# The end of the last expert and the final norm of an encoder block, rearranged over the engines

### What does this kernel compute?

```python
def rms_norm(x, g):
    xf = x.astype(F32)
    y = xf * lax.rsqrt(jnp.mean(xf * xf, axis=-1, keepdims=True) + EPS)
    return (y * g.astype(F32)).astype(x.dtype)
...
        hid = jax.nn.silu(jnp.einsum("td,edf->tef", tb, w_gate)) * jnp.einsum("td,edf->tef", tb, w_up)
        return jnp.einsum("tef,efd->td", hid * cb[..., None].astype(hid.dtype), w_down)
...
        x = x + hier_moe(h, w_group[layer], b_group[layer], w_router[layer], b_router[layer],
                         w_exp_gate[layer], w_exp_up[layer], w_exp_down[layer])
    return rms_norm(x, g_final)
```

### Which lines change?

For the last expert, the first half of the `down` result (bank 5) is signalled on its own, as soon as its last matmuls are done, and is copied and scattered without a wait for the second half. Its four scatter pairs go into eight different banks, so no scatter waits for an addition. They come in another order: first the left halves of both token tiles, then the right ones. ScalarE squares each 128x512 block as soon as it is added, in place of one long square on ScalarE and one on VectorE. GpSimd multiplies the left halves of `x_sb` by `g_final` while the rest is still being added. At the end ScalarE scales the left halves (a copy with a scale, 128x1024), and VectorE does both multiplications of the right halves in one operation. ScalarE's square root table is asked for before the last results come. The branch for overfull experts (more than 64 tokens) is moved behind the copies or the additions; with these inputs it is not taken. The diff, cut:

```diff
+LAST_PAIRS = [(0, 0, (7, 3)), (1, 0, (0, 1)), (0, 1, (2, 4)), (1, 1, (5, 6))]
...
-        junk = [at(2 * SLOT, D), at(3 * SLOT, D)]
+        junk, x_scaled = at(2 * SLOT, 512), at(3 * SLOT, TT, D // 2)
...
             for t in range(TT):
-                for u in range(2):
-                    sp.wait_ge(fin_dve, FINAL_ROWS - 3 + 2 * t + u)
+                for u, ready in enumerate((left_out, right_out)):
+                    sp.wait_ge(ready, t + 1)
                     c = slice(1024 * u, 1024 * u + 1024)
                     sp.dma_start(out[0].rearrange("(t p) d -> p t d", p=P)[:, t, c], x_sb[:, t, c]).then_inc(stored, 16)
...
-                    down_part(piece("down", X, k), k).then_inc(weights_used, 1)
...
-            def down_part(w, k):
+                    down_part(piece("down", X, k), k, X == NE - 1 and k == 3).then_inc(weights_used, 1)
+
+            def down_part(w, k, signal=False):
                 for jj in range(2):
                     for g in range(2):
                         j = 2 * jj + g
                         last = mm(bank(5 + jj)[64 * g:64 * g + 64, :], hid[:, k, :], w[:, 512 * j:512 * j + 512],
                                   start=(k == 0), stop=(k == 3))
+                    if signal and jj == 0:
+                        last.then_inc(last_y, 1)
                 return last
 
             def scatter(X, pair, e=None):
...
@@ -1106,8 +1107,17 @@
                 if not last_one:
                     gate_and_up(X + 1, 0)
                 down(X)
-            for pair in range(4):
-                scatter(NE - 1, pair)
+            pe.wait_ge(ws_ready, NE // 2)
+            pe.wait_ge(gather_read, 2 * NE)
+            pe.wait_ge(added, 8 * (NE - 1))
+            for t, jj, pair_banks in LAST_PAIRS:
+                pe.wait_ge(y_low_in, 2 * NE - 1 + jj)
+                for i, y in enumerate((rows_high, rows_low)):
+                    for g in range(2):
+                        rows = slice(64 * g, 64 * g + 64)
+                        last = mm(bank(pair_banks[g]), ws[rows, (NE - 1) % 2, t, :], y[rows, jj, :], start=(i == 0), stop=(i == 1))
+                        if i:
+                            last.then_inc(scatter_done, 1)
             pe.wait_ge(route_dve, ROUTE_FLAG)
             with pe.If(pe.value_load(over_i[0:1, 0:1], min_val=0, max_val=1) > 0):
                 with pe.Fori(NE, ROUNDS * NE) as n:
...
@@ -1318,23 +1328,39 @@
                 if X % 2 == 0:
                     act.wait_ge(ws_turned, X // 2 + 1)
                     act_(ws.rearrange("p e t n -> p (e t n)"), bank(0), ACT.Copy).then_inc(ws_ready, 1)
-                copy_y(X, used_by("down", X, 3))
+                if X < NE - 1:
+                    copy_y(X, used_by("down", X, 3))
             act.wait_ge(route_dve, ROUTE_FLAG)
-            with act.If(act.value_load(over_i[0:1, 0:1], min_val=0, max_val=1) > 0):
+            act_over = act.value_load(over_i[0:1, 0:1], min_val=0, max_val=1)
+            act_(nlam, one_c, ACT.Sqrt)
+            act.wait_ge(scatter_done, 8 * (NE - 1))
+            act.wait_ge(last_y, 1)
+            act_(rows_high[:, 0, :], bank(5), ACT.Copy).then_inc(y_high_in, 1)
+            act.wait_ge(weights_used, used_by("down", NE - 1, 3))
+            act_(rows_high[:, 1, :], bank(6), ACT.Copy).then_inc(y_high_in, 1)
+            with act.If(act_over > 0):
                 with act.Fori(NE, ROUNDS * NE) as n:
                     act.wait_ge(ws_turned, n - NE // 2 + 1)
                     act_(ws[:, 0].rearrange("p t n -> p (t n)"), bank(3)[:, 0:T], ACT.Copy).then_inc(ws_ready, 1)
                     copy_part(n)
                     silu(n)
                     copy_y(n, 8 * n + 8)
-
-            act_(nlam, one_c, ACT.Sqrt)
-            act.wait_ge(added, 8 * NE)
+                act.wait_ge(added, 8 * ROUNDS * NE)
+
+            n = 8 * (NE - 1)
+            for t, jj, _ in LAST_PAIRS:
+                for g in range(2):
+                    n += 1
+                    act.wait_ge(added, n)
+                    k = 2 * jj + g
+                    act_(junk, x_sb[:, t, NB * k:NB * k + NB], ACT.Square, accum_out=ss_part[:, t, k:k + 1]).then_inc(squared, 1)
+                    act.wait_ge(squared, n - 8 * (NE - 1))
             act.wait_ge(fin_dve, 1)
-            act_(junk[0], x_sb[:, 0, :], ACT.Square, accum_out=fin_ss[:, 0:1]).then_inc(fin_act, 1)
-            act.wait_ge(fin_act, 1)
+            act_(fin_ss, fin_ss, ACT.Sqrt, bias=eps_c[:, 0:1], scale=1.0 / D).then_inc(fin_root, 1)
             act.wait_ge(fin_dve, 2)
-            act_(fin_ss, fin_ss, ACT.Sqrt, bias=eps_c[:, 0:1], scale=1.0 / D).then_inc(fin_act, 1)
+            for t in range(TT):
+                act.wait_ge(x_scaled_in, 2 * t + 2)
+                act_(x_sb[:, t, 0:D // 2], x_scaled[:, t, :], ACT.Copy, scale=fin_ss[:, t:t + 1]).then_inc(left_out, 1)
 
 
         @block.gpsimd
...
@@ -1392,6 +1418,15 @@
             for k in range(4):
                 pool.wait_ge(merge_dve, 4 * k + 4)
                 tt_(gate(0, k), gate(0, k), gate(1, k), ALU.add).then_inc(merge_pool, 1)
+
+            pool.wait_ge(route_dve, ROUTE_FLAG)
+            with pool.If(pool.value_load(over_i[0:1, 0:1], min_val=0, max_val=1) > 0):
+                pool.wait_ge(added, 8 * ROUNDS * NE)
+            pool.wait_ge(final_in, 16)
+            for k in range(4):
+                t, c = k // 2, slice(NB * (k % 2), NB * (k % 2) + NB)
+                pool.wait_ge(added, 8 * (NE - 1) + k + 1)
+                tt_(x_scaled[:, t, c], x_sb[:, t, c], g_last[:, c], ALU.mult).then_inc(x_scaled_in, 1)
 
 
         @block.vector
...
@@ -1843,9 +1878,15 @@
                     dve.wait_ge(gathered, 4 * n + 4)
                     picks(n + 1, slice(2 * n + 2, 2 * n + 4), 2)
                 lower_y(X)
-            for pair in range(4):
-                add_scattered(NE - 1, pair, slice(NE - 1, NE))
-            with dve.If(dve.value_load(over_i[0:1, 0:1], min_val=0, max_val=1) > 0):
+            dve_over = dve.value_load(over_i[0:1, 0:1], min_val=0, max_val=1)
+            n = 8 * (NE - 1)
+            for t, jj, pair_banks in LAST_PAIRS:
+                for g in range(2):
+                    dve.wait_ge(scatter_done, n + 1)
...
@@ -1858,20 +1899,16 @@
                     lower_y(n)
                     for pair in range(4):
                         add_scattered(n, pair, bass.ds(n, 1))
-                dve.wait_ge(final_in, 32)
-
-            fline = Line(dve, fin_dve)
-            fline(V.memset(over_f, 0.0))
-            fline(V.tensor_tensor_reduce(out=junk[1], in0=x_sb[:, 1, :], in1=x_sb[:, 1, :],
-                                         scale=1.0, scalar=0.0, op0=ALU.mult, op1=ALU.add, accum_out=fin_ss[:, 1:2]))
-            dve.wait_ge(fin_act, 2)
-            fline(V.reciprocal(fin_ss, fin_ss))
+
+            dve.wait_ge(squared, 8)
+            V.tensor_reduce(fin_ss, ss_part, AX.X, ALU.add).then_inc(fin_dve, 1)
+            dve.wait_ge(fin_root, 1)
+            V.reciprocal(fin_ss, fin_ss).then_inc(fin_dve, 1)
+            dve.wait_ge(fin_dve, 2)
             dve.wait_ge(final_in, 16)
+            c = slice(D // 2, D)
             for t in range(TT):
-                for u in range(2):
-                    c = slice(1024 * u, 1024 * u + 1024)
-                    fline(stt_(x_sb[:, t, c], x_sb[:, t, c], fin_ss[:, t:t + 1], g_last[:, c], ALU.mult, ALU.mult))
-            assert fline.n == FINAL_ROWS
+                stt_(x_sb[:, t, c], x_sb[:, t, c], fin_ss[:, t:t + 1], g_last[:, c], ALU.mult, ALU.mult).then_inc(right_out, 1)
 
 
 _INS = ["x", "g_mix", "w_in", "conv_w", "a_log", "dt_bias", "gdn_norm_w", "diff_lambda", "diff_norm_w",
```

More of the change, by code:

```diff
@@ L92 @@
 LG_COPIED, GROUP_MAX, TOP_TWO, MASK_READY, RANK_READ, ROUTE_FLAG = 5, 13, 29, 32, 35, 53
-FINAL_ROWS = 7
+LAST_PAIRS = [(0, 0, (7, 3)), (1, 0, (0, 1)), (0, 1, (2, 4)), (1, 1, (5, 6))]
 SCATTER = [(t, jj, g) for t in range(TT) for jj in range(2) for g in range(2)]
@@ L455, in encoder @@
         scatter_done, added = sem("scatter_done"), sem("added")
-        final_in, fin_act, fin_dve, stored = sem("final_in"), sem("fin_act"), sem("fin_dve"), sem("stored")
+        last_y, final_in, stored = sem("last_y"), sem("final_in"), sem("stored")
+        squared, fin_root, fin_dve, x_scaled_in = sem("squared"), sem("fin_root"), sem("fin_dve"), sem("x_scaled_in")
+        left_out, right_out = sem("left_out"), sem("right_out")
         gdn_count = StageCounts(GDN_STAGES)
@@ L605, in _ @@
             with sp.If(sp_over > 0):
-                sp.wait_ge(final_in, 16)
                 with sp.Fori(1, ROUNDS) as r:
@@ L612, in _ @@
                             sp.dma_start(again_target(s), again_source(e, s)).then_inc(full[s], 16)
-                sp.wait_ge(added, 8 * ROUNDS * NE)
-                sp.dma_start(g_last, g_final.partition_broadcast(P)).then_inc(final_in, 16)
             for t in range(TT):
-                for u in range(2):
-                    sp.wait_ge(fin_dve, FINAL_ROWS - 3 + 2 * t + u)
```

(11 more changed lines are left out.)

### What does the profiler show before the change?

The page is one execution under the profiler, slowest core; times in us unless marked ns, Lnnn a source line. Parts: engine busy times, 40 slices in busy tenths (PEclk is TensorE's granted clock), DMA queues, the critical chain, the costliest instruction groups (busy, mean ns, idle before and its releaser), DMA issues.

```text
span 1904.8 us, 31016 instructions
## 1 busy us (share of the span) xinstructions
PE 1812.4 (95%) x13305; PEld 1217.6 (64%) x13305; DVE 904.1 (47%) x1495; ACT 535.3 (28%) x876; POOL 77.7 (4%) x52
## 2 busy tenths in 40 slices
PE   7999999999999999999799999999999999999995
PEld 7978998987898999988643444433444434444331
DVE  6865567655546776675423333323323332323234
ACT  5653343533345665454400000000000000000001
POOL 0011020120200000110000000000000000000000
PEclk9999999999999999999899999999999999999997
DMA  6543333433233447757589999999999999999994
GB/s 237 189 143 112 112 112 112 134 112 132 96 129 119 147 146 254 253 204 265 211 352 421 420 421 420 422 422 421 421 421 420 421 421 421 420 421 420 421 421 190
DMA packets 128005, 539.94 MB, mean 283 GB/s; under 512 B 15601, under 2 KB 15867, under 8 KB 78075
## 3 DMA queue, kind: packets, MB, share of 16 engines
q1 hardware_dynamic: 127595, 537.92, 71.9%
q10 hardware_dynamic: 272, 0.01, 0.0%
HBM read 535.80 MB, written 2.10 MB: 282 GB/s over the span
## 4 chain that ended last, share of the span: by engine, by line
PE 44%; DMA 4%; DVE 2%; issue 0%; SPq 0%; ACT 0%; DVEq 0%; ACTq 0%
PE banks L1001 22%; PE banks L1025 10%; PE banks L987 6%; DMA arena<-in_w_exp_up_dram 4%; PE banks L1040 4%; DVE arena L1816 1%; PE banks L1010 1%; PE banks L973 0%; DVE arena L1873 0%; SPq L547 0%; DVE arena L1865 0%; DVE late L1807 0%; PE banks L958 0%; DVE arena L1707 0%; DVE late L1788 0%
## 5 line engine op out<-in xcount | busy, mean ns | idle before, releaser
L659 PE MATMUL banks<-rounded 128*128 128x256 f32 (+1 forms) x1664 | 513.6, 309 | 8.2 <-DVE rounded L1427 4.6
L660 PE MATMUL banks<-rounded 128*128 128x256 f32 (+1 forms) x1664 | 500.7, 301 | 0.0
L661 PE MATMUL banks<-rounded 128*128 128x256 f32 (+1 forms) x1664 | 500.2, 301 | 0.0
L1427 DVE TENSOR_TENSOR rounded<-arena,rounded 128x512 fp32r<-128x512 f32 x480 | 335.6, 720 | 218.6 <-ACT rounded L1141 216.0
L1141 ACT ACTIVATE rounded<-arena 128x512 fp32r<-128x512 f32 x480 | 296.6, 630 | 396.1 <-PE banks L661 394.0
L1001 PE MATMUL banks<-arena 128*64 128x512 f32 x1400 | 367.3, 597 | 4.5 <-DMA arena<-in_w_exp_up_dram 3.4
L659 PEld LDWEIGHTS banks<-rounded 128*128 128x128 f32 x1664 | 320.0, 192 | 30.0 <-issue 10.0
L661 PEld LDWEIGHTS banks<-rounded 128*128 128x128 f32 x1664 | 320.2, 192 | 10.5
L660 PEld LDWEIGHTS banks<-rounded 128*128 128x128 f32 x1664 | 320.3, 192 | 9.2
L1816 DVE SCALAR_TENSOR_TENSOR arena<-banks,arena 128x512 f32<-128x512 f32 x256 | 192.1, 750 | 225.8 <-PE banks L1040 211.8
L1001 PEld LDWEIGHTS banks<-arena 128*64 128x64 f32 x1400 | 108.9, 137 | 184.2 <-issue 182.6
(11 more groups left out here) (258 smaller groups left out, 1153.0 us busy)
## 6 DMA issues: line engine op xcount, KB each, us to landing
arena<-in_w_exp_down_dram SPq DMA_DIRECT2D x89, 1024.0 KB, 26.4
arena<-in_w_in_dram SPq DMA_DIRECT2D x88, 1024.0 KB, 4.9
arena<-in_w_exp_up_dram SPq DMA_DIRECT2D x88, 1024.0 KB, 24.9
arena<-in_w_exp_gate_dram SPq DMA_DIRECT2D x87, 1024.0 KB, 26.0
upper<-in_w_exp_gate_dram SPq DMA_DIRECT2D x41, 1024.0 KB, 26.1
upper<-in_w_exp_up_dram SPq DMA_DIRECT2D x40, 1024.0 KB, 26.1
upper<-in_w_exp_down_dram SPq DMA_DIRECT2D x39, 1024.0 KB, 26.4
arena<-in_w_out_dram SPq DMA_DIRECT2D x16, 1024.0 KB, 5.3
```

The source lines that it names most:

```text
L659: mm(out, lh, rh, start=first, stop=False, skip_group_check=True)
L660: mm(out, lh, rl, start=False, stop=False, skip_group_check=True)
L661: return mm(out, ll, rh, start=False, stop=final, skip_group_check=True)
L1427: tt_(low, unit(m // 4)[:, m % 4, :], high.bitcast(F32), ALU.subtract).then_inc(split_l, 1)
```

### How long did it take before?

| What | Value |
|---|---|
| median of 3 runs | 1908.4 us |
| lowest and highest run | 1904.33 and 1912.83 us |
| the profiled execution's own time | 1906.66 us |
| its span, first to last instruction | 1904.8 us |
| PE busy | 1812.4 us, 95% of the span |
| DVE busy | 904.1 us, 47% |
| ACT busy | 535.3 us, 28% |
| POOL busy | 77.7 us, 4% |
| mean granted TensorE clock | 0.985 |
| HBM traffic over the span | 282 GB/s |

### What was expected?

TensorE and its weights bound the kernel until the last `down` ends, then a serial chain. First multiplication 6.6 us sooner, first store following by 1.1 instead of 1.3 us, stores unchanged: 1908.4 - 6.8 gives about 1901.6 us, range 1896.5 to 1906.5.

### What happened to the run time?

Run time stayed within half a per cent, down by 0.35%.

The changed kernel takes 1901.17 us (median of 20 runs, 1896.73 to 1905.86), the kernel before 1908.24 us (20 runs). The ratio is 0.9965, with a 95% interval of 0.9958 to 0.9973: 7.07 us less.

What follows compares the result with a forecast made beforehand.

Steps and rivals of the forecast that it cites:

- a serial chain behind the last `down`: After the last `down`: split, scatter, add, squares, root, multiply, store set the end; shortening it gives 6.8 us less in all.
- the earlier first addition: Start of the last additions: early signal and earlier first scatter give about 1 us, first addition at 1881.0 us.
- The additions, too dear: Last expert's additions: with eight banks back to back, four times 1.60 or about 6.4 us, ending 5.2 us sooner.
- The squares, too dear too: ScalarE's 128x512 squares: 0.63 us, taken as 0.9 us each with accumulator read; eight end at 1889.0, a little behind the additions.
- The table load: ScalarE loading its root table in the chain behind the branch; named only as part of the way to 1909 us.
- the likeliest case: The whole kernel at 1901.6 us, 6.8 us less, a gain of 0.36%; within 0.5% had chance 0.81.
- Sum, root and reciprocal: Between squares and first multiplication: they add 0.9 us, so that multiplication starts at 1889.9 instead of 1896.50 us.
- the slower side: Shared tail interferes: GpSimd slows VectorE's additions, ScalarE loads its root table in the chain; with scattered runs 1909 us, no gain.
- The stores set the last stretch, as forecast: End of kernel: stores at about 399 GB/s still need 7.0 us, hiding most of the multiplications' fall from 5.25 to 2.6 us.
- The prediction's way to a slower kernel: In the shared tail GpSimd slows VectorE's additions; with a root table load and scattered runs, 1909 us, no gain.

### Why was the prediction right, and which of its terms were off?

The forecast was 1901.6 us, 6.8 us less; measured were 1901.17 us after 1908.24 us, 7.07 us less (ratio 0.9965, interval 0.9958 to 0.9973). The way was as forecast: a serial chain behind the last `down`, shortened where scatters and additions had waited for each other, with the stores unchanged at its end. That the size was met so closely is in part luck, as two wrong terms of some 1.2 us each cancel.

- **The main cause is that the last scatters and additions stopped taking turns on two banks.** With the old norm put back behind the new scatter, the kernel took 1901.05 us, ratio 0.9963: all of the gain. With only the eight banks taken back it took 1904.44 us, ratio 0.9989, and the eight additions took 9.27 us instead of 5.36; the stretch from the last `down` matmul to the end grew by 3.36 us, half of the 6.69 us by which the change had shortened it (25.32 to 18.63 us). In all, 4.99 of the 6.69 us are the additions (10.35 to 5.36 us) and 1.20 us the earlier first addition (2.77 to 1.57 us after the last `down` matmul). Of the 4.99 us, 1.08 stay when only the banks are taken back (9.27 against 10.35 us). The 1.20 us had been forecast as about 1 us; the early signal behind them was not taken back alone.
- **The additions, too dear.** The prediction took four pairs of 1.60 us, 6.4 us. They took 5.36 us: the new loop drops the wait of an addition for the one before it. With the two banks put back a pair took 1.41 us. This error did not enter the forecast time, as the prediction had the first multiplication wait for the squares, which end behind the additions; so they did, by 1.43 us.
- **The squares, too dear too.** They were put at 0.9 us each and 7.2 us for eight. They took 6.0 us (1883.43 to 1889.43), as they start 0.75 us apart: the read of the accumulator begins before the square's 0.63 us are over.
- **The table load, wrongly left out of the likeliest case.** Sum, root and reciprocal were put at 0.9 us and took 2.10 us. The load stood only in the sentence on the slower side, not in the sum, and it is in the chain: 1.28 us ahead of the root. With one more square root put at the end of the branch for overfull experts, which is never taken here, the load was gone and the stretch after the last `down` fell from 18.63 to 17.25 us. The squares, 1.2 us too dear, and this term, 1.2 us too cheap, cancel: the first multiplication was expected 10.4 us after the last `down` matmul and came 10.46 us after it.
- **So the time was near, but its shares were wrong.** The prediction gave the squares per block, root and reciprocal 1.4 us of the gain; it was 0.37 us (3.90 to 3.53 us from the last addition to the first multiplication), while the last addition ended 6.2 us sooner after `down` and not 5.2. Behind the new scatter this stretch takes 3.41 us with the old norm, 3.53 us with the new norm, and 2.25 us with the new norm without the table load. The new norm is thus worth 1.16 us, 0.25 of it a gap ahead of the old norm's first multiplication, and the load that the new order brought takes 1.28 us back.
- **The branch's flag was not priced.** It says whether any expert has more than 64 tokens. Before, VectorE read it and passed the branch between the last addition and the norm, and 0.80 us went by there; with the read ahead of the additions the gap is 0.06 us in the kernel with the old norm behind the new scatter. This read is the likely reason, but it was not moved alone. It is not free in its new place either: in the changed kernel's chain VectorE spends 0.36 us between the end of its last `rows_low` (1882.28) and the first addition (1882.64), mostly at the line that reads the flag. How much of this the wait for the scatter would have covered is not shown.
- **The stores set the last stretch, as forecast.** The multiplications fell from 5.25 to 2.48 us, but from the first store's issue to the end it stayed at 6.99 us. With all four products back on VectorE that stretch took 6.91 us, and the time from the last `down` matmul to the end was 18.69 instead of 18.63 us. Sharing them among three engines gained next to nothing.
- **GpSimd does not slow VectorE's additions.** The prediction's way to a slower kernel had it do so. The additions took 5.36 us with GpSimd's products beside them and without.

On the table loads, the Trainium skill (ScalarE: Activation LUTs, What ACT_TABLE_LOAD costs) gives 1283 ns for the load and some 1380 ns for a drain with it. The trace agrees on the load, 1.28 us; no drain shows beside it here, where ScalarE had been idle for 0.27 us: dropping the load moved the start of the root, counted from the end of the sum, from 1.38 to 0.10 us. The skill (ScalarE activation tables: per-element evaluation and per-set limits, Table sets in the compiler and the runtime) says that loads are placed per block, by the greedy longest run. That they are placed per block agrees: behind the branch there is a load ahead of the squares (1881.71) although the way taken comes with the root's table, and both loads go when both ways bring it. The longest run is not what these traces show: in the kernel before, a square runs on the root's table without a load, and yet squares and root of the changed kernel got a load each.

### What carries over to other kernels?

Where the last tile's chain has nothing beside it, spend the resources that have become free (here all eight PSUM banks) so that producer and consumer stop waiting for each other in turn. Here that was worth 3.4 us by itself, while moving the norm and the products behind it to other engines gave nothing in all. Before work at the end is split, look at what follows it: here the stores already ran without a gap and hid the saving in the multiplications that feed them. After moving code around a branch look in the trace for new ACT_TABLE_LOADs, also when the branch is never taken, and look at what stands between the last operation ahead of the branch and the first one behind it.

### What was not expected of the hardware?

Eight additions of 128x512 without a wait for each other took 5.36 us, 0.67 us each; with a wait for the addition before it a pair took 1.60 us, and a pair in the changed loop on two banks 1.41 us. The Trainium skill (VectorE: DVE Perf Modes, Two Vector instructions with no wait between them) has an instruction start ahead of the end of the one before it unless it is held. The trace agrees: one addition by itself shows 0.75 us, and eight together 5.36 us, not 6.0.

TensorE's granted clock kept its higher level (2.4 GHz) through the whole block of scatters, while in the kernel before half of it (1.2 GHz) was granted from the wait behind the first pair of scatters on. The busy time by stretches in the kernel before (us, then busy time and count of PE, PEld, DVE, ACT, POOL, then PEclk, DMA share, GB/s):

```profile
1878.00:1882.00 4.00, 1.98 (x12) 0.59 (x8) 1.29 (x2) 2.46 (x4) 0.00 (x0) 1.00 0.00 0
1882.00:1885.00 3.00, 1.31 (x6) 0.50 (x4) 1.50 (x2) 0.11 (x1) 0.00 (x0) 0.72 0.00 0
1885.00:1888.00 3.00, 1.30 (x6) 0.50 (x4) 1.50 (x2) 0.00 (x0) 0.00 (x0) 0.50 0.00 0
```

The same view of the changed kernel:

```profile
1878.00:1882.00 4.00, 3.29 (x18) 1.01 (x16) 0.97 (x2) 1.49 (x3) 0.00 (x0) 1.00 0.07 31
1882.00:1885.00 3.00, 1.87 (x16) 1.37 (x14) 2.77 (x5) 2.50 (x6) 1.46 (x2) 1.00 0.03 5
1885.00:1888.00 3.00, 0.00 (x0) 0.00 (x0) 3.00 (x5) 2.88 (x9) 3.00 (x3) 1.00 0.03 8
1888.00:1891.00 3.00, 0.00 (x0) 0.00 (x0) 0.17 (x2) 2.68 (x6) 0.51 (x1) 0.62 0.00 0
```

Before, the clock falls with three of four scatter pairs still to come, and each of those takes 1.22 instead of 0.73 us, 1.5 us together, all of it in the chain. After, it falls only when TensorE has nothing left to do. This part of the gain comes with the eight banks too, but it does not hang on the clock alone: four pairs at 1.22 us would be 4.9 us (an estimate from these rows), less than the 5.36 us of the additions that now run beside them.
